# The outset of a two-block transformer kernel in column halves: modulation, first weights and first pair of products

**Trace summary.** One profiled execution on the slowest core, in us unless ns is written; L12 is line 12 of the kernel. 1 busy time (PEld: TensorE's weight loads), 2 busy tenths in 40 slices (PEclk: granted clock), 3 DMA queues, 4 the chain that ended last, 5 costly groups with the idle time before them and its releaser, 6 DMA issues.

```text
span 2683.6 us, 38180 instructions
## 1 busy us (share of the span) xinstructions
PE 2431.7 (91%) x14539; PEld 1782.6 (66%) x14540; DVE 1355.6 (51%) x2767; ACT 860.8 (32%) x1484; POOL 214.5 (8%) x168
## 2 busy tenths in 40 slices
PE   6999999999999999999888888789989988888787
PEld 4888788777678888788755544447765765545454
DVE  5666645733442224543664344436965575344445
ACT  3222344656232224322321121114367331121122
POOL 0000002000000000000011111110036001111110
PEclk9999999999999999999989998899999999989899
DMA  8656432411232223223379999996220449999987
GB/s 280 213 192 198 150 102 73 141 47 64 100 105 94 94 101 101 97 79 113 154 306 422 422 422 422 422 412 230 66 108 9 150 183 419 422 422 422 422 335 307
DMA packets 201771, 591.62 MB, mean 220 GB/s; under 512 B 10512, under 2 KB 126432, under 8 KB 152784
## 3 DMA queue, kind: packets, MB, share of 16 engines
q1 hardware_dynamic: 198496, 575.47, 55.7%
q0 software_dynamic: 2896, 14.47, 1.7%
q10 hardware_dynamic: 288, 0.43, 0.1%
HBM read 588.17 MB, written 7.41 MB: 222 GB/s over the span
## 4 chain that ended last, share of the span: by engine, by line
PE 65%; DMA 22%; DVE 6%; ACT 3%; issue 3%; SPq 1%; POOL 1%; DVEq 0%; ACTq 0%; POOLq 0%
PE bank L2156 39%; DMA arena<-in_exp_w 19%; PE bank L2524 7%; PE bank L2248 4%; PE bank L2547 1%; DVE ring_low L1335 1%; SPq L598 1%; PE bank L2412 1%; PE bank L2335 1%; PE bank L2565 1%; PE bank L2759 1%; DMA ring<-in_exp_w 1%; PE bank L2728 1%; PE bank L2493 1%; PE bank L2494 1%
## 5 line engine op out<-in xcount | busy, mean ns | idle before, releaser
L2156 PE MATMUL bank<-parts 128*128 128x512 f32 x2624 | 816.7, 393 | 15.9 <-DVE parts L1341 6.5
L2156 PEld LDWEIGHTS bank<-parts 128*128 128x128 f32 x2624 | 495.0, 189 | 120.9 <-DVE arena L1402 7.3
L2156 PE MATMUL bank<-parts,ring_low 128*128 128x512 f32 x1312 | 513.5, 391 | 0.0
L2524 PE MATMUL bank<-ring,arena 128*32 128x256 f32 x2112 | 305.2, 449 | 83.4 <-DMA arena<-in_exp_w 83.4
L1335 DVE TENSOR_TENSOR ring_low<-ring,parts 128x2048 fp32r<-128x2048 f32 x109 | 245.3, 2253 | 192.3 <-ACT parts L827 183.3
L2524 PE MATMUL bank<-arena 128*32 128x256 f32 x2112 | 305.4, 449 | 31.9 <-issue 25.1
L2156 PEld LDWEIGHTS bank<-parts,ring_low 128*128 128x128 f32 x1312 | 248.2, 189 | 52.2
L827 ACT ACTIVATE parts<-ring 128x2048 fp32r<-128x2048 f32 x109 | 204.4, 1879 | 243.5 <-DMA ring<-in_w_ffn_in 112.7
L754 POOL COPY arena<-U 128x2048 f32<-128x2048 f32 x60 | 112.5, 1905 | 1769.1 <-PE bank L2524 1053.1
L2524 PEld LDWEIGHTS bank<-ring,arena 128*32 128x32 f32 x2112 | 142.2, 124 | 157.5 <-issue 134.1
L2524 PEld LDWEIGHTS bank<-arena 128*32 128x32 f32 x2112 | 145.6, 124 | 82.0 <-issue 49.2
(11 more groups left out here) (378 smaller groups left out, 3535.6 us busy)
## 6 DMA issues: line engine op xcount, KB each, us to landing
ring<-in_exp_w SPq DMA_DIRECT2D x188, 1024.0 KB, 18.8
arena<-in_exp_w SPq DMA_DIRECT2D x132, 1024.0 KB, 18.6
U<-in_exp_w SPq DMA_DIRECT2D x60, 1024.0 KB, 23.2
ring<-in_w_ffn_in SPq DMA_DIRECT2D x44, 1024.0 KB, 7.7
ring<-in_w_ada SPq DMA_DIRECT2D x36, 1024.0 KB, 5.5
ring<-in_w_ffn_out SPq DMA_DIRECT2D x20, 1024.0 KB, 5.1
ring<-in_w_in SPq DMA_DIRECT2D x18, 1024.0 KB, 5.1
ring<-in_conv_w_in SPq DMA_DIRECT2D x12, 1024.0 KB, 5.2
```

Of the source, the lines that this page charges most:

```text
L2156: i = mm(o, a[:, cols[0], cols[1]], b, start=first_ and n == 0, stop=last_ and n == 2)
L2524: x = mm(bank[p][lanes_at:lanes_at + LANES, 0:2 * P].rearrange("p (w n) -> p w n", w=2), XW[:, k, LANES * (2 * p + e):LANES * (2 * p + e) ...
```

**Starting point.**

| | us |
|---|---|
| median of 3 runs | 2680.35 |
| span of the profiled execution | 2683.6 |
| busy TensorE matmul | 2431.7 (91%) |
| busy VectorE | 1355.6 (51%) |
| busy ScalarE | 860.8 (32%) |

**Computes.**

```python
# first block (x: 512 tokens x 1024, all float32)
mod = silu(c) @ w_ada + b_ada                  # 1024 x 9216; shift, scale and gate of three stages
u = rmsnorm(x, g_norm_ffn1) * (1 + sc1) + sh1
h = x + 0.5 * gt1 * (silu(u @ A) * (u @ B)) @ w_ffn1_out      # [A, B] = w_ffn1_in, 2816 columns each
h = h + gt2 * token_mixing(rmsnorm(h) * (1 + sc2) + sh2, ...)
h = h + 0.5 * gt3 * swiglu(rmsnorm(h) * (1 + sc3) + sh3, w_ffn2_in, w_ffn2_out)
x = rmsnorm(h, g_final)
# second block: two layers, each a mixer (short convolution, then sparse attention),
# a layer norm, 64 experts with two per token, a layer norm
```

**Modification.** The 8 modulation chunks of the outset become 4 tiles of rows by 512 columns each, so that two chunks give 512 whole columns; the order is scale, shift (first halves), then, behind the first two weight chunks, scale, shift (second halves). VectorE instead of ScalarE copies the turned tokens from PSUM. Norm, modulation, high parts and rests are made for feature tiles 0 to 3 first, with the first halves of the two weight chunks. TensorE sums both hidden tiles of the first pair (four banks) over feature tiles 0 to 3, then computes the second halves of the modulation in between, and then sums over tiles 4 to 7. The turn of the layer norm vectors moves behind the first pair. Everything from the second pair on stays, but for the index of the chunks in the stream.

```diff
@@ -366,7 +366,7 @@
 
         def ffn_at(i, c):
 
-            return first[f"ffn{i}"] + (2 * c if i else (0 if c == 0 else 5 + 4 * (c - 1)))
+            return first[f"ffn{i}"] + (2 * c if i else (0 if c == 0 else 9 + 4 * (c - 1)))
 
         def ada_of(c):
 
@@ -386,14 +386,15 @@
                     stream.append((flat(w, k0, nk, 512 * half, 512), nk, 512, name + "_used", n))
 
         first["ada"] = 0
-        ada_first = tuple(range(ADA_FIRST))
+        ada_first = tuple(a if a < 4 else a + 2 for a in range(ADA_FIRST))
 
         def ada_chunks(n):
 
             for _ in range(n):
                 a = first["ada"]
                 if a < ADA_FIRST:
-                    stream_a.append((flat(A["w_ada"], 2 * (a % 4), 2, D * (1 - a // 4), D), 2, D, "ada_mm", a + 1))
+                    stream_a.append((flat(A["w_ada"], 4 * (a % 2), 4, D * (1 - a // 2 % 2) + 512 * (a // 4), 512), 4, 512,
+                                     "ada_mm", a + 1))
                 else:
                     stream_a.append((tall(A["w_ada"], 256 * a, 256), KT, 256, "ada_step", steps_before(a) + 8))
                 first["ada"] += 1
@@ -402,7 +403,12 @@
 
             return a * ADA_STEPS - ADA_STEPS * ADA_FIRST
 
-        ada_chunks(ADA_FIRST)
+        ada_chunks(4)
+
+        def ada_at(c):
+
+            return ffn_at(0, c) + (2 if c else 6)
+
         def ffn_stream(i):
             first[f"ffn{i}"] = len(stream_a)
             w = A[f"w_ffn{i + 1}_in"]
@@ -410,7 +416,7 @@
                 stream_a.append((tall(w, 256 * c, 256), KT, 256, "ffn_a", FT * i + 2 * c + 2))
                 stream_a.append((tall(w, FF + 256 * c, 256), KT, 256, "ffn_b", FT * i + 2 * c + 2))
                 if i == 0:
-                    ada_chunks(3 if c in (0, 10) else 2)
+                    ada_chunks({0: 7, 10: 3}.get(c, 2))
             outs(stream_a, f"ffn{i}_out", A[f"w_ffn{i + 1}_out"], FT)
 
         ffn_stream(0)
...
@@ -810,10 +816,6 @@
             for t in range(TT):
                 st.did(A_(U[:, 2 * t:2 * t + 2], xtok[:, t].rearrange("p (a b) -> p a b", a=2), ACT.Square,
                           accum_out=small[:, 60 + t:61 + t]))
-            for k in range(KT):
-                act.wait_ge(sem("x_tp"), k + 1)
-                evac(H[:, k], bank[k % 4][:], "x_h")
-
             def weights_high(i, j=None, more=0):
 
 
...
@@ -891,6 +880,50 @@
                     act.wait_ge(sem("u"), KT)
                     tile_high(UM[0][:, KT - 1], U[:, KT - 1])
 
+            def first_high(i, part):
+
+                which, n = splits[i]
+                landed(act, which, n)
+                C = slice(CHUNK // 2 * part, CHUNK // 2 * part + CHUNK // 2)
+                made = A_(high(i)[0][:, C], ring[:, slots[which][n], C], ACT.Copy)
+                if part == 0:
+                    st.did(made)
+                else:
+                    made.then_inc(sem("w_high"), 1)
+
+            def first_norm():
+
+                act.wait_ge(sem("pool_step"), 4)
+                st.wait()
+                A_(small[:, 56:57], epsc[:, 0:1], ACT.Sqrt)
+                A_(small[:, 48:52], small[:, 60:64], ACT.Sqrt, scale=1.0 / D, bias=epsc[:, 0:1]).then_inc(sem("root"), 1)
+
+                def row(g):
+                    act.wait_ge(sem("ada_mm"), 2 * g + 2)
+                    if g >= 2:
+                        act.wait_ge(sem("ada_sum"), g - 1)
+                    evac(AROW[:, g % 2], bank[4 + g % 2][:], "ada_row")
+
+                def tile(k):
+                    act.wait_ge(sem("normed"), k + 1)
+                    A_(UP[0][:, k], U[:, k], ACT.Identity, bias=mod[:, k:k + 1]).then_inc(sem("t_high"), 1)
+
+                row(1)
+                first_high(0, 0)
+                act.wait_ge(sem("ada_mod"), 4)
+                tile(0)
+                tile(1)
+                first_high(1, 0)
+                tile(2)
+                tile(3)
+                first_high(0, 1)
+                first_high(1, 1)
+                row(2)
+                row(3)
+                act.wait_ge(sem("ada_mod"), ADA_FIRST)
+                for k in range(4, KT):
+                    tile(k)
+
             def ffn(i):
                 a, silu, base, s0 = sem("ffn_a"), sem("ffn_silu"), FT * i, split_at[f"ffn{i}"]
 
@@ -904,6 +937,9 @@
                 for j in range(2):
                     tile(j, j)
                 weights_high(s0 + 3)
+                if i == 0:
+                    act.wait_ge(sem("side_tp"), 1)
+                    evac(LROW[0:64], bank[7][0:64, 64:64 + P], "side_out")
                 with act.Fori(0, 3) as it:
                     for r in range(3):
                         more = it * (16 if i else 32)
...
@@ -1570,36 +1604,67 @@
 
             st.did(nc.vector.memset(CZ, 0.0))
             st.wait()
-            nc.vector.tensor_copy(CZ[:, :, 0:1], csil[:].unsqueeze(2)).then_inc(sem("ada_cz"), 1)
-
-            def vector(v):
-                if v == 0:
-                    dve.wait_ge(sem("ada_mm"), 4)
-                    for h in range(2):
-                        nc.vector.tensor_copy(AROW[:, h], bank[4 + h][:]).then_inc(sem("ada_row"), 1)
-                dve.wait_ge(sem("ada_sum"), v + 1)
-                c = KT * (1 - v)
-                TTn(mod[:, c:c + KT], bank[7][:, 16 * v:16 * v + KT], par[:, PC["b_ada"] + c:PC["b_ada"] + c + KT], ALU.add)\
-                    .then_inc(sem("ada_mod"), 4)
-
-            dve.wait_ge(sem("keep"), 16)
-            roots(0)
-            vector(0)
-            dve.wait_ge(sem("ada_mod"), 4)
-            modulated_gains(0)
-            dve.wait_ge(sem("rstd"), 1)
-            st.wait()
-            for k in range(KT):
+            nc.vector.tensor_copy(CZ[:, :, 0:1], csil[:].unsqueeze(2)).then_inc(sem("opening"), 1)
+
+            def vector(g):
+
+                dve.wait_ge(sem("ada_sum"), g + 1)
+                c = KT * (1 - g % 2) + 4 * (g // 2)
+                TTn(mod[:, c:c + 4], bank[7][:, 4 * g:4 * g + 4], par[:, PC["b_ada"] + c:PC["b_ada"] + c + 4], ALU.add)\
+                    .then_inc(sem("ada_mod"), 2)
+                dve.wait_ge(sem("ada_mod"), 2 * g + 2)
+                if g % 2 == 0:
+                    C = slice(2 * g, 2 * g + 4)
+                    seq(STT(out=gains[:, C], in0=mod[:, c:c + 4], scalar=1.0, in1=par[:, PC["g_ffn1"] + 2 * g:PC["g_ffn1"] + 2 * g + 4],
+                            op0=ALU.add, op1=ALU.mult))
+
+            def first_low(i, part):
+
+                dve.wait_ge(*((sem("act_step"), TT + i + 1), (sem("w_high"), i + 1))[part])
+                n = slots["a"][splits[i][1]]
+                C = slice(CHUNK // 2 * part, CHUNK // 2 * part + CHUNK // 2)
+                TTn(ring_low[:, n, C], ring[:, n, C], high(i)[0][:, C].bitcast(F32), ALU.subtract)\
+                    .then_inc(sem(("opening", "w_low")[part]), 1)
+
+            def normed(k):
                 STT(out=U[:, k], in0=H[:, k], scalar=gains[:, k:k + 1], in1=bank[6][:],
                     op0=ALU.mult, op1=ALU.mult).then_inc(sem("normed"), 1)
-            vector(1)
-            weights_low(0)
-            dve.wait_ge(sem("ada_mod"), ADA_FIRST)
-            for k in range(KT):
+
+            def rest_of(k):
                 dve.wait_ge(sem("t_high"), tiles_at["ffn0"] + k + 1)
                 STT(out=UP[1][:, k], in0=U[:, k], scalar=mod[:, k:k + 1], in1=UP[0][:, k].bitcast(F32),
                     op0=ALU.add, op1=ALU.subtract).then_inc(sem("t_low"), 1)
-            weights_low(1)
+
+            dve.wait_ge(sem("ada_mm"), 2)
+            nc.vector.tensor_copy(AROW[:, 0], bank[4][:]).then_inc(sem("ada_row"), 1)
+            vector(0)
+            for k in range(KT):
+                dve.wait_ge(sem("x_tp"), k + 1)
+                nc.vector.tensor_copy(H[:, k], bank[k % 4][:]).then_inc(sem("x_h"), 1)
+                if k == 6:
+                    dve.wait_ge(sem("keep"), 16)
+                    roots(0)
+            dve.wait_ge(sem("x_h"), KT)
+            dve.wait_ge(sem("rstd"), 1)
+            normed(0)
+            vector(1)
+            first_low(0, 0)
+            rest_of(0)
+            normed(1)
+            rest_of(1)
+            normed(2)
+            first_low(1, 0)
+            rest_of(2)
+            normed(3)
+            rest_of(3)
+            first_low(0, 1)
+            first_low(1, 1)
+            vector(2)
+            for k in range(4, KT):
+                normed(k)
+            vector(3)
+            for k in range(4, KT):
+                rest_of(k)
             ffn(0)
             gated_add("ffn0_out", 6, 0, 1)
 
@@ -2089,23 +2154,21 @@
             def ada_rows(a):
 
                 landed(pe, "a", ada_first[a])
-                if a == 4:
-                    pe.wait_ge(sem("ada_row"), 2)
+                if a >= 4:
+                    pe.wait_ge(sem("ada_row"), a // 2 - 1)
                 w = chunk("a", ada_first[a])
-                for half in range(2):
-                    for k in range(2):
```

(90 more changed lines are left out.)

**Outcome.** Change in run time: +1.2%.

The changed kernel takes 2713.26 us (median of 4 runs, 2710.83 to 2714.59); the runs of before beside it have a median of 2680.44 us. The medians differ by 32.8 us. The ratio of the runs is 1.0116, with a 95% interval of 1.0102 to 1.013, which is 31 us (27 to 35).

The account below looks back on a forecast made before the run. TensorE was taken to set the end, running almost without a gap from the first hidden pair on. 2680.4 + 29 lost - 5 gained, less 1 for doubt on the load rate, gave 2703 us, range 2692 to 2713.

Parts of the forecast that it names:

- The pair starts near 30 us and ends near 61 us, a gain of 5.: First hidden pair: first product near 30 us instead of 42.03, end near 61 instead of 66.9, some 5 us gained.
- The loads behind the pair bring the second pair's first weights after 19 us.: After the first pair: three modulation and two weight chunks, 5 MB, load only from its end, taking 19 us.
- VectorE and ScalarE need 17 us more up to the second weights: Second pair: ScalarE 1.9 us, VectorE 2.3, gate product 0.7, two modulation chunks at 4.9 us, another 2.3.
- The last three products of the second pair add 16 us, at 5.4 us each.: Second pair's end: three products at 5.4 us add 16, so it ends about 52 us after the first, formerly 22.
- Nothing of the added time is given back.: Feed-forward from the first pair: TensorE runs almost without a gap, so gaps added or removed pass to the end.
- Forecast at that point were 24: Net delay behind the second pair: 29 us lost against some 5 us gained in the first pair.
- the doubt on the loads: Final sum: 1 us taken off for uncertainty about the load rate behind the first pair.
- On the other side stood a kernel of 2674 us, with the loads at over 400 GB/s and the outset saving 25 us.: Outset and loads: 5 MB at over 400 GB/s, outset saves 25 us instead of 5, about 2674; unlikely, faster 0.04.

**Why the prediction was right in its direction and short in its size.**

The main cause of the outcome is the order of slots in the weight ring. The change puts the first two weight chunks into ring slots 4 and 5, and the modulation chunks that come to these slots next, ahead of the second pair's weights, may be loaded only when the first pair of hidden tiles is done with them. SyncE issues all loads in one order, so everything behind them waits too: the second pair's first weights were issued at 65.3 us instead of 38.7, and the DMA engines moved almost nothing from 40 to 62 us. The prediction named this wait; two runs show it from both sides. With nothing changed but the slots of the later chunks the changed kernel took 2684.9 us instead of 2713.3, so 28 of its 33 us go with this one expression (by the ratios to the kernel before, timed beside each, 1.0116 became 1.002). With nothing changed in the old kernel but that those loads wait for the first pair's first matrix, that one took 2709.5 us, 27.6 us more.

The hold shows in SyncE's queue. It waits 35.2 us for TensorE and issues the first of the held loads at 62.66 us, as the pair's last products end (63.32), and from 40 to 62 us the DMA engines show 0 to 11 GB/s.

Point by point:

- *The pair starts near 30 us and ends near 61 us, a gain of 5.* The start was 28.7 us, the end 63.3: a gain of 3.6 us. Right in kind. From the first product to the end the pair took 34.6 us instead of 24.9: 32 modulation matmuls (3.7 us), the column sums (1.6 us) and a wait of 2.0 us for VectorE are now inside it, and its own 96 matmuls took 27.3 us instead of 24.9, as they run at a granted clock of about a half in two stretches (0.50 from 28.7 to 34 us, 0.51 from 52 to 55.4) instead of one (0.50 from 42 to 47 us before).
- *The loads behind the pair bring the second pair's first weights after 19 us.* They took 20.5 us (63.3 to 83.84). The estimate, from three loads in the old trace and a fourth added, was 1.5 us short.
- *VectorE and ScalarE need 17 us more up to the second weights*: high parts, rests, the gate product, two modulation chunks and the rests of the second weights. Measured 16.8 us, from 83.84 to 100.6. Right.
- *The last three products of the second pair add 16 us, at 5.4 us each.* This step was mis-sized: they took 19.3 us, from 100.6 to 119.9. Behind 4.2 us of idle time the first matmuls of the second product run at 0.43 us each, against 0.23 later, and it is the products behind the last wait that set the end. The prediction priced all three alike, at 5.4 us for 24 matmuls or 0.225 us each, although the old trace has the same slow start in its first pair, where the granted clock was 0.88 from 42 to 67 us.
- *Nothing of the added time is given back.* At a stretch of 144 matmuls far behind the first feed-forward, 713 us into the kernel before (the stage mark), the changed one is 30.7 us late. The steps above add up to 30.0: 56.6 us from the end of the first pair to the end of the second, where it was 21.8, less the 3.6 us of the start and a wait of 1.2 us. Forecast at that point were 24. The difference is 1.5 us of loads, 3.3 us of slow matmuls, 1.4 us of smaller gain at the start and 0.7 us that the steps don't hold, less 0.2 us for VectorE and ScalarE. The prediction, 2703 us, also took off 1 us for the doubt on the loads, and that doubt went the other way. The median of all runs, 2713.26 us, lies just beyond the upper edge of 2713 us that was given.
- *On the other side stood a kernel of 2674 us, with the loads at over 400 GB/s and the outset saving 25 us.* The loads ran mostly at 230 to 360 GB/s. And the outset doesn't save 25 us even where the wait is gone: with only the slots of the later chunks changed the first pair ended near 61.2 us and the kernel took 2684.9 us, still not faster than before (ratio 1.001 to 1.0029).

So the outset in halves is by itself worth nothing at the end here. Its 13 us of earlier start shrink to some 4 to 6 us at the end of the pair. With the slots changed, the next wait, 4.6 us for the second pair's second weights, and slow matmuls behind it (a granted clock of 0.66 from 71.5 to 76.5 us) take them back. One reason is the halving itself: in the old kernel the first matrix of the pair is used up ahead of the second, and the second pair's second weights go out at 61.5 us, 5 us before the pair's end; in halves both matrices are used up only at the end, and the load goes out at 60.8 us, hardly sooner although the pair ends 5.5 us earlier. The other is VectorE, which has two modulation chunks to do before it makes these rests. The outset in halves also depends on the early weights: with all eight modulation chunks loaded ahead of the first weights again, the weights land at 36 us, the first product comes at 39.3 us, the pair still needs its 34 us, and the kernel takes 2696.5 us.

What stays open is a difference of 2 to 3.5 us between the delay at the stage mark and that of the medians. With only the slots changed the mark stands 0.2 us late and the median 3.6 us, while the profiled span of that run, 2680.4 us, is shorter than the 2683.6 of before. A part of it is scatter between single executions: from 1280 us to a stretch of matmuls at 2084 us, far behind the change, the profiled execution of before needs 803.5 us, that with the slots changed 800.5 and the others 800.5 to 803.2. And the profiled execution with the slots changed is the fastest of its ten runs (2682.39 us).

**What to carry to other kernels.**

When chunks are reordered in a ring with one issuing queue, write down for every chunk which event frees its slot, and look at the first one that is freed late: everything behind it goes out no earlier, and the time at which the next needed weights are issued is the number to compare. A stage that starts 13 us sooner is worth only what its end moves, and of that only what the next wait leaves. And the slow clock behind idle time cost something here only where no other engine's wait followed it: the three products behind the second pair's last wait took 19.3 us instead of the 16 forecast, while 24 matmuls made 1.9 us faster ahead of that wait gained nothing. In a forecast from traces like these, price the products behind the last wait with the slow start that the trace shows there, and leave it out for those ahead of a wait that another engine ends.

**What the runs showed of the hardware.**

Not expected was where the low clock costs. Behind 25.4 us of idle time TensorE's first matmuls of 512 columns start 0.43 us apart (three in 1.28 us), and from 92.8 us on, 4 us later, 0.23 us apart (three in 0.68 us). The granted clock is 0.50 from 89.15 to 92.8 us and 0.99 from there to 96.4. The 4.2 us wait that follows is followed by such a slow start too, of 5 us, from 100.6 to 105.9 us, at a granted clock of 0.50. With TensorE kept busy for most of the long wait, the next 24 matmuls took 5.73 instead of 7.61 us, and the kernel was no faster, as VectorE ended the next wait.

In these runs the length of a wait alone didn't decide whether the clock fell. A wait of 2.0 us inside the first pair was followed by slow matmuls (52 to 55.4 us, clock 0.51) in the changed kernel, and not in the one with the slots changed (clock 1.00 from 50 to 60 us). Behind a wait of 3.3 us the matmuls were slow with the old load order (82.6 to 85.3 us, clock 0.50), and behind one of 3.4 us they were not slow in the kernel with the 104 extra matmuls (clock 1.00 from 88 to 94 us), though the granted clock was 1.00 just before both (74 to 78 and 84 to 88 us).

In the changed kernel three of these matmuls took 1.28 us, 427 ns each, at a granted clock of 0.50. At 0.99 they took 0.68 us, 227 ns each, with about one weight load of 0.19 us to a matmul (89 loads, 16.57 us in all, and 90 matmuls in the 20 us from 110 to 130 us).
